# The first weight tile's high half moves to the end of the stage in front, at nine linear products

**Trace summary.** One profiled execution on the slowest core, in us unless ns is written; L12 is line 12 of the kernel. 1 busy time (PEld: TensorE's weight loads), 2 busy tenths in 40 slices (PEclk: granted clock), 3 DMA queues, 4 the chain that ended last, 5 costly groups with the idle time before them and its releaser, 6 DMA issues. The chain is left out here.

```text
span 4378.2 us, 81697 instructions
## 1 busy us (share of the span) xinstructions
PE 4174.4 (95%) x30502; PEld 3791.4 (87%) x30528; DVE 3057.8 (70%) x5297; ACT 1788.8 (41%) x2614; POOL 37.9 (1%) x54
## 2 busy tenths in 40 slices
PE   9988999989998899999999999999998899999998
PEld 8956999969895689899888898998886699899887
DVE  5575565645625559887888598878885569887887
ACT  4324343343423344444333444443333444444333
POOL 0000000000000001000000010000000000000000
PEclk9988999999999999999999999999999999999999
DMA  6643667527420157555777475557771167556775
GB/s 229 217 138 106 231 202 232 188 84 233 158 87 30 39 159 229 174 176 186 234 234 233 154 229 175 175 186 234 235 235 63 63 191 228 163 175 202 235 234 184
DMA packets 298266, 783.48 MB, mean 179 GB/s; under 512 B 32912, under 2 KB 132240, under 8 KB 297232
## 3 DMA queue, kind: packets, MB, share of 16 engines
q1 hardware_dynamic: 298000, 779.78, 56.6%
HBM read 728.27 MB, written 51.38 MB: 178 GB/s over the span
## 5 line engine op out<-in xcount | busy, mean ns | idle before, releaser
L262 ACT ACTIVATE ring_hi<-ring 128x1024 fp32r<-128x1024 f32 x1173 | 1243.2, 1061 | 1945.7 <-PE banks L283 1220.3
L268 DVE TENSOR_TENSOR ring_lo<-ring,ring_hi 128x1024 fp32r<-128x1024 f32 x1173 | 1436.1, 1225 | 704.4 <-ACT ring_hi L262 689.8
L279 PE MATMUL banks<-h_parts,ring_hi 128*128 128x256 f32 x4824 | 1209.3, 288 | 17.1 <-ACT ring_hi L262 15.8
L280 PE MATMUL banks<-h_parts,ring_hi 128*128 128x256 f32 x4824 | 1187.6, 284 | 0.0
L279 PEld LDWEIGHTS banks<-h_parts,ring_hi 128*128 128x128 f32 x4824 | 927.5, 192 | 33.6 <-issue 22.9
L280 PEld LDWEIGHTS banks<-h_parts,ring_hi 128*128 128x128 f32 x4824 | 928.7, 193 | 0.3
L294 PE MATMUL banks<-h_parts,ring_hi 128*128 128x512 f32 x3048 | 763.5, 392 | 0.4 <-DVE h_parts L1884 0.4
L283 PE MATMUL banks<-h_parts,ring_lo 128*128 128x256 f32 x4824 | 679.1, 284 | 0.9 <-DVE ring_lo L268 0.6
L294 PEld LDWEIGHTS banks<-h_parts,ring_hi 128*128 128x128 f32 x3048 | 548.1, 189 | 99.5 <-issue 1.4
L283 PEld LDWEIGHTS banks<-h_parts,ring_lo 128*128 128x128 f32 x4824 | 624.5, 192 | 2.5 <-DVE ring_lo L268 2.5
L297 PEld LDWEIGHTS banks<-h_parts,ring_lo 128*128 128x128 f32 x3048 | 415.8, 190 | 29.7
(11 more groups left out here) (237 smaller groups left out, 3833.3 us busy)
## 6 DMA issues: line engine op xcount, KB each, us to landing
ring<-peer_u_dram SPq DMA_DIRECT2D x384, 512.0 KB, 4.0
ring<-peer_v_dram SPq DMA_DIRECT2D x384, 512.0 KB, 3.9
act_store<-acts_out SPq DMA_DIRECT2D x384, 128.0 KB, 3.3
scratch<-act_store SPq DMA_DIRECT2D x384, 128.0 KB, 3.7
ring<-ffn_gate_dram SPq DMA_DIRECT2D x88, 512.0 KB, 3.8
ring<-ffn_up_dram SPq DMA_DIRECT2D x88, 512.0 KB, 3.6
ring<-ffn_down_dram SPq DMA_DIRECT2D x88, 512.0 KB, 3.6
big<-mod_w_dram SPq DMA_DIRECT2D x80, 512.0 KB, 4.6
```

What stands on the lines that cost most here:

```text
L262: self.nc.scalar.activation(self.hi[:, n % 2], self.ring[:, self.slot(j)], ACT.Copy).then_inc(self.count("tile_hi").sem, 1)
L268: self.nc.vector.tensor_tensor(self.lo[:, self.slot(j)], self.ring[:, self.slot(j)], self.hi[:, n % 2].bitcast(F32), ALU.subtract).then_in ...
L279: self.nc.tensor.matmul(out, w, b_hi, start=opens and m == 0, stop=False)
L280: self.nc.tensor.matmul(out, w, b_lo, start=False, stop=False)
```

**Old kernel.**

| | before |
|---|---|
| median of three runs | 4378.73 us (4378.06 to 4379.34) |
| time of the profiled execution | 4379.97 us |
| span of the profiled execution | 4378.2 us |
| TensorE matmul, busy | 4174.4 us (95%) |
| VectorE, busy | 3057.8 us (70%) |
| ScalarE, busy | 1788.8 us (41%) |
| mean granted TensorE clock | 0.978 of full |
| `split_hi` (L262), 1173 times | 1061 ns each on average |
| `split_lo` (L268), 1173 times | 1225 ns each on average |

**Reference program.**

```python
# first block, each layer
x = x + 0.5 * swiglu(rms_norm(x, g[0]), ...)
x = x + even_mixer(...)      # or odd_mixer; both end in  concat([...]) @ w_out
x = x + 0.5 * swiglu(rms_norm(x, g[2]), ...)

# second block, each layer
hx = rmsnorm(x, norm1_g[i]) * (1.0 + sc1) + sh1
proj = hx @ w_in             # in even_mixer_2 and odd_mixer_2
y = concat([...]) @ w_out
x = x + g1 * y
hx = rmsnorm(x, norm2_g[i]) * (1.0 + sc2) + sh2
q = hx @ w_q                 # peer: first for x, in layer 0 then for ctx
```

**Patch.**

`mix_out` and `linear` no longer begin with `split_hi(act, 0)`. The same call now stands at the end of ScalarE's list in `mod_norms`, and in `split_input` wherever that stage fetches tiles. It waits for the same transfer and writes the same buffer as before. Nothing else differs.

```diff
@@ mix_out, scalar @@
-            k.split_hi(act, 0)
             for j in range(1, KD + 1):
                 k.split_hi(act, j)
                 if j > 1:
@@ split_input, scalar @@
             for n in range(2):
                 c = slice(n * H, (n + 1) * H)
                 nc.scalar.activation(dst[:, 0, c], src[:, c], ACT.Copy).then_inc(hi.sem, 1)
+            if ahead:
+                k.split_hi(act, 0)
```

**Predicted.** The prediction took the kernel as bound by TensorE (95% busy). Savings of 5.3 us at `mod_norms` and 3.3 us at `split_input` made 8.6, less 0.6 gave 8 us (0.18%): 4370.7 us, range 4367.5 to 4375.0.

**After the run.** About level: a run takes 0.14% less time than it did.

The changed kernel takes 4371.91 us (median of 20 runs, 4364.60 to 4377.31). The kernel before, run 20 times beside it, takes 4378.47 us (4371.86 to 4383.97). The ratio is 0.9986 with a 95% interval from 0.998 to 0.9992: about 6.6 us faster, by 3.5 to 8.8 us. Single runs of one kernel spread over 12 us, so a single pair of runs would say little.

The account below looks back on a forecast made before the run.

Parts of the forecast that it names:

- a change within 0.2%: Whole kernel: the outcome given chance 0.60, against 0.37 for faster and 0.03 for slower by over 0.2%.
- TensorE waits for the first conversion: Where the change acts: TensorE's first real product waits for the first high half, 1.44 us idle in the last `mod_norms`.
- Step 1: In `mod_norms`: the 1.06 us conversion would end 0.7 us before the zero products, so be wholly hidden.
- Step 2: After `mod_norms`: TensorE starts about 0.05 us after the stage opens, not 1.1; 1.05 us saved five times, 5.3 us.
- 0.6 us off in all for later starts: Whole sum: 0.6 us deducted from 8.6 us for later starts of TensorE's own list.
- Step 3: In `split_input`: tile lands after about 4 us, conversion ends level with zero products; 0.6 to 1.05 us saved four times, 3.3 us.

Follow-up runs that it names:

- run 20: Not a label but a verb phrase: the kernel before, unchanged, was run 20 times beside the changed kernel; median 4378.47 us.

**Why the prediction was right, and where its steps were not.**

**What moved the time.** The change is worth about 6.6 us, 4378.47 to 4371.91, and it comes from the five places where the stage in front is `mod_norms`. With the change in those five alone the kernel took 4372.23 us, with it in the four `split_input` places alone 4375.44 us; the kernel before took 4378.00 us beside them, and the second of the two is within its noise (ratio 0.9998, interval 0.9989 to 1.0007). Among runs of that chip with a mean granted clock of 0.980 of full, those with the five places changed average 4372.5 us, those with the four changed 4375.1 us and those of the kernel before 4375.1 us. In the stage in front TensorE runs products of zeros (the zero products below), and the next stage opens when the last engine is done. About 2 to 3 us of the gain is the wait itself: in the two traces the time from the end of the zero products to TensorE's first product falls by 3.6 us over the five and rises by 1.5 us over the four. The rest comes with the clock, which TensorE is granted at full (2.4 GHz) or at half (1.2 GHz). Over 20 runs of the changed kernel its mean reading is 0.9803 of full, over 33 runs of the kernel before, taken beside the experiments, 0.9794. Among runs with a reading of 0.980 the changed kernel averages 4372.9 us (11 runs) and the kernel before 4375.7 (14 runs), 2.9 us apart and good to about 1 us, which agrees with the 2.1 us net from the traces. The other 3 us or so go with the reading: 2.6 of the 5.5 us between the averages of these two sets, 3.7 if all is counted against the measured 6.6. The reading follows the `mod_norms` part: 0.9805 with those places alone changed, 0.9794 with the `split_input` places alone (11 runs each).

**The total.** I forecast 8 us less, 4370.7 us, with a range from 4367.5 to 4375.0, and put most weight on a change within 0.2%. All of that held, and so did the idea that TensorE waits for the first conversion and that what is saved of this wait reaches the end. But the terms for the wait add up to 8 us, where the traces have 2.1 and runs at equal clock 2.9. That the clock gave another 3 us or so, and thereby brought the total close, was luck.

**Step 1, "wholly hidden in `mod_norms`": held only at half clock.** I said that the conversion would end before the zero products and so cost nothing in the five `mod_norms` places. I read one place, where the zero products end 1.80 us behind ScalarE, and took it for five. At full clock they end 0.34 us behind it, and before the change the stage ended with VectorE, 0.65 us behind. The conversion now ends 0.95 us behind ScalarE's last other work and holds the stage open, and the place saves 0.51 us (TensorE starts 1.59 instead of 2.10 us behind). At half clock it is hidden and the place saves 0.82 us (2.43 instead of 3.25). In the kernels with 31 such places in a row both kinds appear again with these numbers.

**Step 2, "TensorE starts 0.05 us after the opening": mis-sized.** Behind VectorE's first instruction of the new stage it starts 0.15 us later in unrolled products and 0.32 to 0.36 us later where `linear` begins with a loop (`na_in`, `peer_q`), which the conversion had hidden. In the last place it starts 0.62 us after the end of the zero products, where I had allowed 0.38. I had taken 0.6 us off in all for later starts; as an estimate from these rows it should have been about 1.6 us (0.28 in four places, 0.10 in five). With step 1 this leaves `mod_norms` 3.6 us, not 5.3.

**Step 3, `split_input` saves 3.3 us: the step that failed.** There the wait grew by 1.5 us in the two traces. In these stages the first weight tile is still on its way when ScalarE has finished its copies. It was estimated to land about 4 us after its issue, and it did: the conversion starts 3.7 to 4.4 us after it. But I set this against zero products that end 5.08 us after the issue, again a place at half clock; at full clock they end 3.5 us after it. The conversion then ends 1.3 to 1.9 us behind the zero products. And what follows a late tile is now conversion and then the passage to the next stage (0.31 us, and 0.15 us more to the first product), where the old order made the passage while it waited for the tile. With 31 such places in a row and the tiles fetched one product earlier the wait at full clock fell from 1.68 to 0.46 us and a place with its product from 29.12 to 27.95 us, which shows the cause. The Trainium skill, "DMA: Bandwidth & Descriptors", section "Anatomy of one DMA — SWDGE (gpsimd) path", puts a single transfer issued by GpSimd at about 2.0 us fixed plus its bytes over 436 GB/s; as an estimate that is 3.2 us for 512 KB. Here SyncE's queue issues four together, and the conversion can start on the first 3.7 to 4.4 us after its issue; the traces decide.

**What the prediction lacked: the clock's share.** It had no term for it, and about 3 us of 6.6 go with it; this made up for the terms that were too large. With the last `mod_norms` and its product repeated 30 times the same move saved 75.6 us in 35 places. The traces give 17 us of it to the wait and 54 to zero products that ran at 2.4 instead of 1.2 GHz. A shorter wait is not needed for this: with the old order and 5 more zero products in each of 30 places that kernel got 16.6 us faster (7193.67 to 7177.09 us), and half-clock time fell from 407 to 284 us, though the average wait grew from 1.44 to 1.57 us. Between places that do the same work, zero products that met half clock for 6.8 us, for 3.4 us and not at all stand side by side in that trace, so the moment at which a place comes matters. In the real kernel the clock's share does not lie in the nine places alone: an attention stage that the change does not touch had 10.2 us at half clock in the trace before and none in the trace after. That its 3 us or so come from shifted moments is argued from all this and from the averages over runs; a run of the real kernel that shifts its moments and changes nothing else was not made.

**What to carry to other kernels.**

Work moved in front of a stage boundary is free only while something else there ends later, and only if its data are there: look at every such place, at either clock level, and bring the transfer forward before the work that depends on it (TensorE's wait went from 1.68 us, or 1.55 before any move, to 0.46 us that way). A change that shifts the moments of a kernel by microseconds can change the granted clock and with it the time by as much as its own effect; compare runs at an equal clock reading, or repeat the place some 30 times, before the whole difference is given to the mechanism.

**What the runs showed of the hardware.**

- With `mod_norms` and its product repeated every 64.85 us, 30 of 31 places had the same stretch of 6.8 us at half clock, from 6.1 us before the end of ScalarE's last input conversion to 0.7 us after it. With periods of about 62.6, 64.3 and 65.4 us (medians) the stretches shrank to 3.4 us or vanished in most places, after the same 3.27 us of idleness. With 5 more zero products in each of 30 places the kernel was 16.6 us faster, with 10 more 28 us slower.
- The Trainium skill, "TensorE: Matmul & The Clock Gate", section "What's actually happening", says that the window in which the chip looks at TensorE's activity is free-running and "doesn't reset when your kernel starts". By that rule equal idleness can cost differently at different moments, and these traces agree: behind 3.27 us of idleness the 24 zero products took 8.27, 7.04 and 5.57 us.
- The passage from stage to stage takes about 0.3 us from the end of the last engine to the next stage's first instruction (0.29 to 0.34 us behind the zero products, 0.30 to 0.31 us behind the conversion), but the engine that comes last is not the same in each place.
